# Hybrid decoder block on 8 cores: retention taken by heads in nine chunks of 114 own tokens, its steps set between projections, and the other half's state from normed tokens times decayed keys

## What was changed

1. **Tables.** Each token's decay is taken against a fixed token (513 of the own part): values are scaled by `vdec` as they leave PSUM, a query needs no scale, and the group norm takes the remaining factor into its root (`dd`, `dd2`). The scores then need only one 0/1 mask for all heads, and the state needs no decay between chunks. The tables cosT, sinT, decT, qdec, rg_bc, reloaded by SP per group or head, go; `rotT` (other half) and `rotS` (own) are each loaded once.
2. **Start.** The list `start_plan` sets the first 8 tiles (other half) among 12 w_ada slabs, and tiles 8 and 9 behind the 14th and 16th. The normed tokens of the other half stay (`xh`). x has 3 buffers instead of 4. Then 32 products "key" (4 extra slab loads of w_in 16 to 19, 8 tiles, 16 matmuls of 256 columns) give the other half's keys with tokens on partitions, ScalarE scales them by `kdec`, VectorE rotates them in three instructions; tiles 10 to 15 are set among them. "ks" sums the keys over tokens (16 matmuls of 512), and "mt" forms MT = xh^T x keys (32 products of 8 matmuls of 512 columns), which VectorE turns to the modulated tokens' (scale A1c, shift B1c). The other half's values and queries are never projected: the state is MT^T x w_v, 16 matmuls a head ("s0").
3. **Retention.** By heads: q, k (3 products each of 342 own tokens x 16 matmuls), g (6 products, features on partitions), v (9 chunks of 114 tokens). The state of a head stays in PSUM bank 3, and each chunk's "kv" adds to it; ScalarE copies it (`Sb`) ahead of each chunk. The 25 side steps of a head (`ret_side`) are woven among quarters of other projections. The halo tokens are part of chunk 0.

```diff
+        for j in range(4):
+            loads.append((("w_in", 16 + j, 0, NKC), ring_n % 4, 1))
...
+        def ret_side(h):
+            out = [("kt", h, 0), ("sc", h, 0), ("kt", h, 1), ("kv", h, 0), ("sc", h, 1), ("kv", h, 1), ("kt", h, 2),
+                   ("kv", h, 2), ("sc", h, 2), ("y", h, 0), ("kv", h, 3), ("kv", h, 4), ("y", h, 1), ("kv", h, 5),
+                   ("kv", h, 6), ("zt", h, 0, 0), ("y", h, 2), ("zt", h, 0, 1), ("kv", h, 7), ("y", h, 3),
+                   ("zt", h, 1, 0), ("zt", h, 1, 1), ("y", h, 4), ("zt", h, 2, 0), ("zt", h, 2, 1)]
...
+        for r in range(4):
+            a = [e for kind in "qk" for h in (2 * r, 2 * r + 1) for e in ret_main(kind, h)]
+            att_plan += woven(a, ret_side(2 * r - 1)) if r else a
+            att_plan += ret_main("g", 2 * r) + [("mod", 4 * r), ("mod", 4 * r + 1)]
+            att_plan += ret_main("v", 2 * r) + [("s0", 2 * r)]
+            att_plan += woven(ret_main("v", 2 * r + 1), ret_side(2 * r)) + [("s0", 2 * r + 1)]
+            att_plan += ret_main("g", 2 * r + 1) + [("mod", 4 * r + 2), ("mod", 4 * r + 3)]
+        att_plan += [("retbuf", 0)] + woven(pair_main(0), ret_side(7)) + [("retbuf", 1)]
...
+                elif e[0] == "kv":
+                    pe.wait_ge(*E.on("Sb", h, c))
+                    pe.wait_ge(*E.on("ktok", h, c // 3))
+                    pe.wait_ge(*E.on("vtok", h, c))
+                    pe.matmul(psb[3][:, 0:256], ktok[0:114, c, :], vv2[h % 2][0:114, c, :], start=False, stop=True,
+                              skip_group_check=True).then_inc(*E.up("pe_ret", "full", *e))
+                elif e[0] == "y":
+                    pe.wait_ge(*E.on("Sb", h, cs_[-1]))
...
+                        pe.matmul(ps[0:114, u * 256:(u + 1) * 256], sTm[0:114, c, :], vv2[h % 2][0:114, c, :],
+                                  start=True, stop=False)
+                        i = pe.matmul(ps[0:114, u * 256:(u + 1) * 256], qT[h % 3][:, c * 114:(c + 1) * 114],
+                                      Sb[:, c, :], start=False, stop=True)
```

On VectorE a "y" of two chunks is two statistics and two aggregates, one product with `dd2`, a wait for ScalarE's root (Ln, then Exp), and two short products; ScalarE then writes both normed chunks to `zb` (AF.Identity with scale and bias). ScalarE takes its steps in the list's order:

```diff
+                if e[0] in ("s0", "kv"):
+                    sc.wait_ge(*E.on("full", *e))
+                    sc.activation(Sb[:, c, :], psb[3][:, 0:256], AF.Copy).then_inc(*E.up("act_ret", "Sb", h, c))
...
+                    sc.wait_ge(*E.on("var", h, gi))
+                    sc.activation(r, r, AF.Ln, bias=epsc[0:114, :]).then_inc(*E.up("act_ret"))
+                    sc.activation(r, r, AF.Exp, scale=-0.5)._wait_ge(*E.prev()).then_inc(*E.up("act_ret", "root", h, gi))
+                    sc.wait_ge(*E.on("nb", h, gi))
+                    for u, c in enumerate(cs_):
+                        sc.activation(zb[0:114, c, :], ps[0:114, u * 256:(u + 1) * 256], AF.Identity,
```

More of the change, by code:

```diff
@@ L70, in _const_tables @@
[L70 to L74, removed]
+    out["rotS"] = np.stack([np.concatenate([cos, cos], 0), np.concatenate([sin, -sin], 0)], 1)[:, :, WIN - STR:]
@@ L394, in write_program @@
                 ring("w_down", dg, k0, nk)
-        where = {s: i for i, (s, _) in enumerate(loads)}
+        where = {s[0] + ((1,) if len(s) == 3 else ()): i for i, s in enumerate(loads)}
         place = {i: slab_t[:, i] for i in range(4)}
@@ L700, in proj, with ret_product @@
                     E.also("slabfree", where[s])
+            def ret_product(it, q):
+                kind, h, a, p = it
+                s = ("w_in", {"q": 12 + h // 2, "k": 16 + h // 2, "v": 20 + h, "g": 28 + h}[kind], 0, NKC)
+                sl = slab_of(*s)
+                if q == 0:
+                    need_slab(*s)
+                    product(main_no[it] % 3, "rp", *it)
+                    if it == ("q", 0, 0, 0):
+                        pe.wait_ge(*E.on("hT", 15))
+                ps = psb[main_no[it] % 3]
+                for kc in range(4 * q, 4 * q + 4):
+                    if kind == "v":
+                        i = pe.matmul(ps[0:114, 0:256], hS[:, kc, p * 114:(p + 1) * 114], sl[:, kc, :],
+                                      start=kc == 0, stop=kc == 15)
+                    else:
+                        m = a if kind == "g" else h % 2
+                        c0, w = parts[p]
+                        i = pe.matmul(ps[:, 0:w], sl[:, kc, m * 128:(m + 1) * 128], hS[:, kc, c0:c0 + w],
+                                      start=kc == 0, stop=kc == 15)
+                if q == 3:
+                    i.then_inc(*E.up("pe_ret", "full", "rp", *it))
+                    if kind != "v":
+                        E.also("slabfree", where[s])
@@ new lines, in sync_program @@
+                sp.dma_start(out=xt[t % 3], in_=din["xw"][t * 128:(t + 1) * 128, :]).then_inc(
+                    *E.up("x%d_in" % (t % 3), "x", 1, t, by=16))
+            sp.wait_ge(*E.on("full", "mt", 15, 1))
+            sp.dma_start(out=rotS, in_=din["rotS"]).then_inc(*E.up("rotS_in", "rotS", by=16))
+            for h in range(8):
+                sp.wait_ge(*E.on("free", "zt", h, 2, 1))
+                sp.dma_start(out=zTs[2 * h:2 * h + 2].rearrange("a p t -> p a t"), in_=zst[h % 2]).then_inc(
+                    *E.up("zst%d_out" % (h % 2), "zsout", h, by=16))
```

796 lines of the change are left out of this document (395 added, 401 removed).

## The program it belongs to

```
h = rms_norm(x) * (1 + scale1) + shift1            # scale1, shift1 from silu(c) @ w_ada
qa, ka, va, qr, kr, vr, gr, ga, gb = split(h @ w_in)
ya = moba_attention(...) @ w_attn_br
qr, kr = rotary(qr), rotary(kr) * 128**-0.5         # 8 heads, key dim 128, value dim 256
# retention, chunks of 128 tokens, decay d_h per token and head:
scores = (q_i . k_j) * d_h**(i-j)  for j <= i in the chunk
state  = d_h**128 * state + (k_j * d_h**(127-j)).T @ v_j
yr = scores @ v + (q_i * d_h**(i+1)) @ state_before_chunk
yr = (head_group_norm(yr) * ret_norm_g * silu(gr)) @ w_ret_br
x  = x + gate1 * ((sigmoid(ga)*ya + sigmoid(gb)*yr) @ w_o)
x  = x + gate2 * ((silu(conv(h2 @ w_up)_gate) * conv_val) @ w_down)
```

## Where the time went without the edit

| | us |
|---|---|
| median of 2 runs | 3263.52 |
| lowest, highest run | 3190.36, 3336.68 |
| the profiled execution | 3162.18 |
| span of its slowest core (7) | 3160.6 |
| spans of its eight cores | 3123.3 to 3160.6 |

### Its profile

One profiled execution on the slowest core, in us unless ns is written; L12 is line 12 of the kernel. 1 busy time (PEld: TensorE's weight loads), 2 busy tenths in 40 slices (PEclk: granted clock), 3 DMA queues, 4 the chain that ended last, 5 costly groups with the idle time before them and its releaser, 6 DMA issues.

```text
span 3160.6 us, 54595 instructions; the slowest of 8 cores (3123.3 to 3160.6 us)
## 1 busy us (share of the span) xinstructions
PE 2586.6 (82%) x21144; PEld 1922.1 (61%) x21144; DVE 1424.9 (45%) x3118; ACT 724.4 (23%) x1376; POOL 107.6 (3%) x197
## 2 busy tenths in 40 slices
PE   2357767766666649999979999989799999999999
PEld 2225535535534536667756666688466666668888
DVE  2355445454445442656654211237455555551111
ACT  3301101100100123655632111005233333330000
POOL 1000000000000000000000000000000000000000
PEclk9998888887887869999989999989899999999999
DMA  9961341332232225233263456245334444336553
GB/s 221 206 110 33 56 99 28 56 69 44 56 77 49 56 54 104 60 73 78 60 106 56 73 90 105 56 132 150 98 69 79 81 81 74 71 71 137 127 127 91
DMA packets 74522, 273.42 MB, mean 87 GB/s; under 512 B 11292, under 2 KB 35868, under 8 KB 47772
## 3 DMA queue, kind: packets, MB, share of 16 engines
q0 software_dynamic: 33552, 195.08, 34.1%
q1 hardware_dynamic: 40720, 74.85, 7.9%
HBM read 443.97 MB, written 21.01 MB: 147 GB/s over the span
## 4 chain that ended last, share of the span: by engine, by line
PE 68%; DVE 14%; DMA 12%; issue 2%; ACT 2%; another core or an unknown queue 1%; SPq 0%; DVEq 0%; POOL 0%; ACTq 0%; POOLq 0%
PE ps L530 30%; PE ps L836 10%; PE ps L605 7%; PE ps L697 6%; DMA A<-xw 4%; PE ps L628 4%; PE ps L689 3%; DMA A<-sinT 2%; PE ps L796 2%; DMA zTs<-A 2%; PE ps L751 1%; PE ps L734 1%; DMA slab<-w_ada 1%; DVE A L916 1%; DMA x1s<-A 1%
## 5 line engine op out<-in xcount | busy, mean ns | idle before, releaser
L530 PE MATMUL ps<-hT,slab 128*128 128x342 bf16 (+3 forms) x6464 | 992.2, 315 | 49.5 <-DVE hT L1197 20.6
L530 PEld LDWEIGHTS ps<-hT,slab 128*128 128x128 bf16 x6464 | 619.9, 97 | 418.4 <-issue 60.6
L836 PE MATMUL ps<-slab,A 128*128 128x256 bf16 x2816 | 307.7, 273 | 0.4 <-DVE hT L1197 0.4
L836 PEld LDWEIGHTS ps<-slab,A 128*128 128x128 bf16 x2816 | 275.4, 98 | 32.7 <-issue 0.9
L1195 DVE SCALAR_TENSOR_TENSOR hT<-ps,C,hT 128x342 f32<-128x342 f32 (+1 forms) x264 | 151.3, 573 | 270.0 <-ACT hT L1389 238.3
L697 PE MATMUL ps<-hT,slab 128*128 128x342 bf16 (+1 forms) x1216 | 250.0, 338 | 16.3 <-DVE A L1013 15.6
L1389 ACT ACTIVATE hT<-ps,C 128x342 f32<-128x342 f32 (+1 forms) x264 | 168.5, 638 | 395.0 <-PE ps L530 324.9
L605 PE MATMUL ps<-slab,hT 128*128 128x256 bf16 x2048 | 234.1, 279 | 0.0
L605 PEld LDWEIGHTS ps<-slab,hT 128*128 128x128 bf16 x2048 | 204.8, 100 | 27.5
L1334 ACT ACTIVATE A<-ps,C 128x512 bf16<-128x512 f32 (+1 forms) x216 | 143.8, 672 | 167.8 <-DVE ps L1088 109.0
L1031 DVE SCALAR_TENSOR_TENSOR A<-A,ps 128x342 f32<-128x342 f32 x96 | 49.0, 511 | 279.5 <-PE ps L530 275.0
(11 more groups left out here) (138 smaller groups left out, 2620.5 us busy)
## 6 DMA issues: line engine op xcount, KB each, us to landing
slab<-w_in POOLq DMA_DIRECT2D x52, 1024.0 KB, 9.0
slab<-w_ada POOLq DMA_DIRECT2D x48, 1024.0 KB, 13.4
slab<-w_up POOLq DMA_DIRECT2D x44, 1024.0 KB, 8.8
A<-xw SPq DMA_DIRECT2D x16, 1024.0 KB, 29.8
slab<-w_down POOLq DMA_DIRECT2D x16, 1024.0 KB, 8.8
A<-xw SPq DMA_DIRECT2D x9, 912.0 KB
x1s<-A SPq DMA_DIRECT2D x9, 912.0 KB
slab<-w_ret_br POOLq DMA_DIRECT2D x8, 1024.0 KB, 7.8
```

What stands on the lines that cost most here:

```text
L530: i = pe.matmul(ps[:, 0:w], sl[:, kc, m * 128:(m + 1) * 128], rhs(kc), start=kc == 0, stop=kc == nk - 1)
L836: i = pe.matmul(psb[t][:, 0:256], actT[:, kc, t * 128:(t + 1) * 128], sl[:, kk, :], start=kc == 0, stop=kc == NFC - 1)
```

## Timing with the edit

The kernel now needs 8.2% less time.

The changed kernel takes 2911.81 us (median of 11 runs, 2895.09 to 3285.7), the kernel before 3177.66 (median of 10). Some executions of either kernel ran several per cent longer, at a lower clock on one die or both, and the ratio leaves these out. It is 0.9177, with a 95% interval of 0.9141 to 0.9214: 8.2% faster, where 11.3% was forecast. The profiled execution took 2906.15 us, its slowest core 2904.6, against the forecast 2804. The direction is right and the time lies inside the range, though nearer to the times of rivals A (2916) and C (2921) than to the forecast; of the 358 us forecast, 256 came. What follows is mostly about the other 102.

The account below looks back on a forecast made before the run. Bytes were taken to bound the start and latency in a fixed order the retention, where TensorE stood 340.8 us. Retention of 439 + 73 + 13 = 525 us would end at 810, not 1168: 3162.2 - 358 = 2804 us, range 2720 to 2930.

Parts of the forecast that it names:

- rivals A: Retention: each y and kv chain holds TensorE nearly in full, 179 us of stalls instead of 67, 2916 us; chance 0.12.
- rival C: Retention, keys and MT run at a clock of 0.81 while dense, 117 us more, 2921 us; chance 0.08.
- signs of being wrong: Start beyond 180 us, over 150 us idle in retention, dense clock near 0.8, or third stage over 20 us longer.
- signs of being right: First key product near 150 us, q product 285, attention pair 810; retention clock above 0.9; third stage near 1992 us.
- Both named waits: TensorE's waits in the old retention: 166.3 us ahead of the ninth output, 98.6 ahead of the key transpositions.
- Beside it VectorE has 3 instructions ...: hidden: Key products: VectorE's 1.3 us a product hides behind TensorE's 1.8; 6 us more if that cover were gone.
- The q/k windows' term: Retention's three q/k windows with side steps: VectorE's work is longer than TensorE's by 9 us each, 27 us of stall.
- term of 13 us: Retention: a granted clock of 0.97 adds 3% to TensorE's 439 us of work.
- built from the same instructions before and after: Third stage, from the first attention pair on: unchanged but for one head's 25 side steps, near 1992 us.
- The wait of "retbuf": Retention's edge: the wait for the last store of retention results costs some 3 us.
- B, a start that gains nothing: The first key slab comes only at 180 us, as w_in's did before: 2833 us, or 2844 with lagging slabs; chance 0.13.
- D, slower: 200 side steps inside TensorE's projections each wait their whole chain of 3.9 us: 780 instead of 73, 3511 us; chance 0.02.

Follow-up runs that it names:

- early norm: The changed kernel with VectorE norming tiles 10 to 15 two key products before their transposition: 2893.53 us, ratio 0.9116 to the kernel before.
- with zeros: The changed kernel with scale and shift of the first norm multiplied by 0 on all cores, so retention and attention compute with zeros: 2870.75 us.

## Afterwards

### Why the prediction was right or wrong

**The time: inside the range, the forecast itself 102 us too low.** That the range holds it is in part luck: its upper end was set by rivals A and C, with chances of 0.12 and 0.08, and neither of them came in full. What filled it were the key stage, the lower clock and a store's wait, some 30, 36 and 19 us, taken up below. Of the signs of being wrong, two came: a clock near 0.8 in dense stretches, and a third stage longer by more than 20 us. Of the signs of being right, the first q product near 285 us (it came at 313), the attention pair near 810 (874) and a clock above 0.9 (0.85) did not.

**What bounded the kernel: right.** Latency in a fixed order did. Both named waits, 265 of 341 us, are gone. A slip in reading changed nothing: the fifteenth slice, in which the stages meet, has 0.4, and 0.9 begins at the sixteenth.

**Start: right.** 151 forecast, 154.8 measured, from 6.1 and 3.7 us of DMA time a slab and a tile.

**Keys: the step "Beside it VectorE has 3 instructions ...: hidden" failed.** It compared throughput and priced lost cover at 6 us. Six tiles stand among the products in the same order on three engines: a tile's norm waits on VectorE for the last key's rotation, that for ScalarE's scaling, that for the product, and TensorE stands for all of it, six times some 3.7 us, and the granted clock over the stage is 0.90. Of the 100 us it was busy 74 (forecast 70) and stood 26. The early norm took 22 of the 31 us back.

**TensorE's own work: right.** 439 + 13 forecast with head 7's side steps; with zeros 448 without them; they are 7 us, and run in the first pair.

**Stalls in the retention: right in place, a little small in size.** 73 forecast, 81 measured. The q/k windows' term, 27, measured 38.6; the v windows' 40 measured 36.6, so a part of one miss was hidden by the other.

**Clock: the term of 13 us was mis-sized**, and with it the weighing of rival C. I took 1.00 in a dense stretch of the kernel before, at 1900 us, as evidence for dense retention. That stretch is the merge, with matmuls of 342 columns as in q, k and g, and still it did not vouch for them. Its larger group in the kernel before, 1900 to 2000 us, at a granted clock of 1.00:

```profile
L530 PE MATMUL ps<-hT,slab 128*128 128x342 bf16 x400 | 58.6, 307 | 0.0
```

The lower clock cost another 30 us in retention and 6 in attention. That the retention would meet it, where the merge and the MLP do not, no row of before shows. Rival C's mechanism came at some 36 of its 117 us, beside the forecast and not in its place.

**The third stage: the step "built from the same instructions before and after" failed** for its first two pairs. The wait of "retbuf" was priced at 3 us; the store took 23 and TensorE stood 18.9, because the key mean is queued behind it. Head 7's steps add 7, which I had counted in the retention; clock, 6. That leaves some 6 of the 38.6 unassigned, and their cause open.

**Rivals.** A, the chains in full: no, 81 us of standing and not 179 and more. B, a start that gains nothing: no, the first key product came at 154.8 us and not at 180. C: in part, as said. D, slower: no.

### What to carry to other kernels

When side work is woven into a dense engine's order, list for each step what stands ahead of it in every other engine's queue: a comparison of the engines' total work in a stage, as the forecast made for the keys, shows none of the 22, 19 and 20 us that three small reorderings gave back. Put the step that frees the next (a state copy, a norm, a wait for a store) ahead of the long chain, not behind it. And do not price TensorE's clock from one dense stretch for another, even one of the same matmuls: give the lower clock a term of its own, and settle it by a run with zeros, which shows what the clock costs while every wait stays.

### What the runs showed of the hardware that was not expected

In some dense stretches with data, cores ran at a granted clock of 0.81 (175 ns instead of 145 a matmul of 342 columns), worth 30 us in the retention. With zeros on all cores, or on two of each die's four (one execution), this was gone. It is not a matter of density alone: the MLP stage, 600 us with TensorE busy throughout, shows 1.00, and an order of side steps with 20 us less waiting did not meet it in the retention, on 16 cores of 16 in two runs. Nor is it a matter of the die alone: two cores of a die went through the retention at 450 us of busy time while the other two had 491 and 494. The MT products showed either clock from run to run, 58 or 72 us. The eight stores of 0.5 MB from 128 partitions took 5.9 to 23.1 us to land, 9.9 in the median; the slowest landed while the core's DMA engines were 0.95 busy with weights and it.
